# The first group of a hybrid recurrent step: weight tile by weight tile, or row by row over all six key tiles

### What is the reference?

```python
def mixer(h, s_gla, s_hgrn, w_in, ...):
    p = h @ w_in
    qa, ka, va, ga, lra, qb, fb, ib, gb = jnp.split(p.astype(jnp.float32), idx, axis=-1)
    ...
    log_alpha = jax.nn.log_sigmoid(lra @ w_a2 + b_a) / GATE_NORM
    ...
    f = lb + (1.0 - lb) * jax.nn.sigmoid(fb)
    kb = 1.0 - f
    ...
    # both head groups: S_t = diag(a_t) S_(t-1) + k_t v_t^T, o_t = S_t^T q_t

def trunk(x, ...):
    m, sa, sb = mixer(rmsnorm(x, norm_mix), ...)
    x = x + m
    x = x + swiglu(rmsnorm(x, norm_ffn), w1, w3, w2)
    return rmsnorm(x, norm_final), ...
```

### Which lines change?

The first group goes row by row over all six key tiles. Transfer `A0` brings row 0 of x and of weight unit 0, the new `B0` brings row 0 of units 1 and 2, and `A1` to `A7` bring a row of x with all three units; the `W` transfers are gone, and the bytes are the same in sum. `B0`, `A2` and `A4` are issued by ScalarE. ScalarE and VectorE split a row in three steps each: x, unit 0, units 1 and 2 together. TensorE runs 8 throwaway products instead of 13; tile sums for all eight rows stay open in six banks; unit 2 of the last two rows comes last, with the spreading of the scales between them, and the low-rank product stands behind the group instead of inside it. ScalarE reads the spread scales, and VectorE the gate columns, between the two halves of the second group's x. The space of the `A` transfers is given to later transfers once the low-rank product has run, as before.

```diff
@@ -75,9 +75,8 @@
 OWN_FIRST = [("Q", 0), ("Q", 1), ("Q", 2), ("V", 0), ("V", 1), ("V", 2), ("V", 3)]
 W2_PARTS = [(0, 8), (8, 8), (16, 6)]
 
-FIRST_K = 1
-A_WORDS = FIRST_K * (WIDE + 256)
-UNITS = [("A", i, A_WORDS) for i in range(KD // FIRST_K)] + [("W", 1, 2048), ("W", 2, 2048), ("R", 0, 3 * D)]
+FIRST = [("A", 0, WIDE + 256), ("B", 0, 512)] + [("A", k, WIDE + KC) for k in range(1, KD)]
+UNITS = FIRST + [("R", 0, 3 * D)]
 UNITS += [("X", i, KD // 2 * WIDE) for i in range(2)] + [("R", 1, 3 * D), ("X", 2, KD * NT[2]), ("R", 2, D)]
 UNITS += [(kind, i, 2048) for kind, i in OWN_FIRST]
 for _i in range(KD):
@@ -92,8 +91,10 @@
 UNITS += [("D", 3 * p + i, n * 256) for p in range(4) for i, (_, n) in enumerate(W2_PARTS)]
 U = {(k, i): u for u, (k, i, _) in enumerate(UNITS)}
 
-SPLIT = [U["W", 1], U["W", 2]] + [U["X", i] for i in range(3)] + [U["T", i] for i in range(KD)]
-FIRST_STEPS = 2 * FIRST_K
+SPLIT = [U["X", i] for i in range(3)] + [U["T", i] for i in range(KD)]
+FIRST_STEPS = 3
+ON_ACT = [U["B", 0], U["A", 2], U["A", 4]]
+
 
 OWN = [u for u, (kind, _, _) in enumerate(UNITS) if kind in "EQVGOFD"]
...
@@ -606,20 +610,18 @@
             def settle():
                 act.wait_ge(act_own, count)
 
-            def key_weight(i, k, src):
-
-                return nc.scalar.activation(res_hi[:, i, k], src, ACT.Copy, scale=pv[:, V_GMIX + k:V_GMIX + k + 1])
-
-            def first_parts(a):
-
-                act.wait_ge(*landed(U["A", a]))
-                x, w = first_views(a)
-                for e in range(FIRST_K):
-                    k = FIRST_K * a + e
-                    nc.scalar.activation(x0_hi[:, k], x[:, e], ACT.Copy).then_inc(first_hi, 1)
-                    if k == 0:
-                        act.wait_ge(pv_ld, 16)
-                    key_weight(0, k, w[:, e]).then_inc(first_hi, 1)
+            def first_parts(k):
+
+                act.wait_ge(*landed(U["A", k]))
+                first, both = first_weights(k)
+                nc.scalar.activation(x0_hi[:, k], first_x(k), ACT.Copy).then_inc(first_hi, 1)
+                if k == 0:
+                    act.wait_ge(pv_ld, 16)
+                g = pv[:, V_GMIX + k:V_GMIX + k + 1]
+                nc.scalar.activation(res_hi[:, 0, k], first, ACT.Copy, scale=g).then_inc(first_hi, 1)
+                if k == 0:
+                    act.wait_ge(*landed(U["B", 0]))
+                nc.scalar.activation(res_hi[:, 1:3, k], both, ACT.Copy, scale=g).then_inc(first_hi, 1)
 
             def split_hi(u, which=range(2)):
...
@@ -697,15 +691,15 @@
                 act.wait_ge(pe_tr, j + 1)
                 nc.scalar.activation(in_two(kt_hi, j), turned_place(j), ACT.Copy, scale=rst[:, j:j + 1]).then_inc(trh_act, 1)
 
+            for u in ON_ACT:
+                act.dma_start(raw_of(u), source(u)).then_inc(landed(u)[0], 16)
             act.dma_start(lr_raw[:], lowrank).then_inc(lr_ld, 16)
             act.preload_act_table_set(EXP_LN)
-            for a in range(KD // FIRST_K):
-                first_parts(a)
+            for k in range(KD):
+                first_parts(k)
             act.wait_ge(set_done, 1)
             act.wait_ge(lb_sub, 1)
             nc.scalar.activation(lbw[:, 1:3], lbw[:, 1:3], ACT.Exp).then_inc(lb_exp, 1)
-            split_hi(U["W", 1])
-            split_hi(U["W", 2])
 
             def spread_read(i):
@@ -764,8 +758,8 @@
 
             rows(0)
             split_x_hi(0)
+            spread_read(0)
             split_x_hi(1)
-            spread_read(0)
             act.wait_ge(wa2_ld, 16)
             nc.scalar.activation(wa_hi[:], wa2[:], ACT.Copy).then_inc(wa_act, 1)
...
 
...
+            def first_parts(k):
+
+                first, both = first_weights(k)
+                dve.wait_ge(first_hi, FIRST_STEPS * k + 1)
+                nc.vector.tensor_tensor(x0_lo[:, k], first_x(k), x0_hi[:, k].bitcast(F32), ALU.subtract).then_inc(first_lo, 1)
+                dve.wait_ge(first_hi, FIRST_STEPS * k + 2)
+                if k == 0:
+                    dve.wait_ge(pv_ld, 16)
+                g = pv[:, V_GMIX + k:V_GMIX + k + 1]
+                nc.vector.scalar_tensor_tensor(out=res_lo[:, 0, k], in0=first, scalar=g, in1=res_hi[:, 0, k].bitcast(F32),
+                                               op0=ALU.mult, op1=ALU.subtract).then_inc(first_lo, 1)
+                dve.wait_ge(first_hi, FIRST_STEPS * k + 3)
+                nc.vector.scalar_tensor_tensor(out=res_lo[:, 1:3, k], in0=both, scalar=g, in1=res_hi[:, 1:3, k].bitcast(F32),
+                                               op0=ALU.mult, op1=ALU.subtract).then_inc(first_lo, 1)
...
@@ -1102,8 +1078,8 @@
             dve.wait_ge(con_ld, 16)
             diagonals(0)
             split_lo(U["X", 0])
+            gate_columns(0)
             split_lo(U["X", 1])
-            gate_columns(0)
             dve.wait_ge(wa_act, 1)
             nc.vector.tensor_tensor(wa_lo[:], wa2[:], wa_hi[:].bitcast(F32), ALU.subtract).then_inc(wa_done, 1)
@@ -1420,26 +1396,27 @@
                 last.then_inc(pe_z, 1)
 
             pe.wait_ge(ones_set, 1)
-            warm(13)
-            for k in range(KD):
-                pe.wait_ge(first_lo, 2 * k + 2)
-                for s in range(2):
-                    key_tile(0, 0, s, ps[:, s], [k])
+            warm(8)
+
+            def first_tile(k, r):
+
+                pe.wait_ge(first_lo, FIRST_STEPS * k + (2 if r == 0 else 3))
+                for t in range(2):
+                    last = key_tile(0, r, t, ps[:, 2 * r + t], [k])
+                return last
+
+            for k in range(KD - 2):
+                for r in range(3):
+                    first_tile(k, r)
+            for k in (KD - 2, KD - 1):
+                for r in range(2):
+                    last = first_tile(k, r)
+            last.then_inc(pe_b, 1)
+            first_tile(KD - 2, 2)
+            spread_scales(0)
+            first_tile(KD - 1, 2).then_inc(pe_a, 1)
             pe.wait_ge(lr_done, 1)
             low_rank(0)
-            for half in range(2):
-                for k in range(KD // 2 * half, KD // 2 * (half + 1)):
-                    if k % (KD // 2) < KD // 2 - 1:
-                        pe.wait_ge(key_lo, half * (KD // 2 - 1) + k % (KD // 2) + 1)
-                    else:
-                        pe.wait_ge(lo_done, split_count(U["W", 1], half))
-                    for s in range(2):
-                        last = key_tile(0, 1, s, ps[:, 2 + s], [k])
-            last.then_inc(pe_b, 1)
```

More of the change, by code:

```diff
@@ L104 @@
 WK = RES + 2 * 3 * KD * 256
-EARLY = {("A", i): RAW + A_WORDS * i for i in range(KD // FIRST_K)}
-EARLY.update({("W", 1): RAW + KD // FIRST_K * A_WORDS, ("W", 2): XH + 6144, ("R", 0): WK + 2310, ("X", 0): KT, ("X", 1): KT + TILES * KC,
+EARLY = {("A", 0): RAW, ("B", 0): RAW + WIDE + 256, ("A", KD - 1): XH + 6144}
+EARLY.update({("A", k): RAW + (WIDE + KC) * k for k in range(1, KD - 1)})
+EARLY.update({("R", 0): WK + 2310, ("X", 0): KT, ("X", 1): KT + TILES * KC,
               ("R", 1): RAW, ("X", 2): RAW + 3 * D, ("R", 2): RAW + 4 * D})
@@ L305, in build @@
         set_done, lb_sub, lb_exp, lb_done = sem("set_done"), sem("lb_sub"), sem("lb_exp"), sem("lb_done")
-        key_hi, key_lo = sem("key_hi"), sem("key_lo")
         lr_ld, lr_done, wa_act, wa_done = sem("lr_ld"), sem("lr_done"), sem("wa_act"), sem("wa_done")
@@ L361, in parts @@
             kind, i, words = UNITS[u]
-            if kind == "W":
-                return [r[:, i].rearrange("p k n -> p (k n)") for r in (res_hi, res_lo)]
             return t_hi[i % 2][:], t_lo[i % 2][:]
@@ L387, in split_count, with first_x, first_weights @@
             return 2 * SPLIT.index(u) + half + 1
-        def first_views(a):
-            x, w = early["A", a][:, 0:FIRST_K * WIDE], early["A", a][:, FIRST_K * WIDE:]
-            return [v.rearrange("p (k n) -> p k n", k=FIRST_K) for v in (x, w)]
+        def first_x(k):
+            return early["A", k][:, 0:WIDE]
+        def first_weights(k):
+            both = early["B", 0][:] if k == 0 else early["A", k][:, WIDE + 256:]
+            return early["A", k][:, WIDE:WIDE + 256], both.rearrange("p (r n) -> p r n", r=2)
         def by_k(u, k):
@@ L415, in consumed @@
             kind, i, _ = UNITS[u]
-            if kind == "A":
+            if kind in "AB":
                 return first_lo, FIRST_STEPS * (i + 1)
@@ L433, in group_ps, with source @@
             return ps[:, b, 0:2 * TILE_W].rearrange("p (t n) -> p t n", t=2)[:, :, 0:N]
+        def source(u):
+            kind, i, _ = UNITS[u]
+            return (xstream if kind in "AXTR" else wstream)[kind + str(i)].rearrange("(p w) -> p w", p=P)
         @block.sync
@@ L440, in load @@
                     sp.wait_ge(*consumed(q))
-                    if UNITS[q][0] == "A":
+                    if UNITS[q][0] in "AB":
                         sp.wait_ge(*low_rank_read(0))
@@ L451, in load @@
                 sp.dma_start(raw_of(u), source(u)).then_inc(landed(u)[0], 16)
-            def source(u):
```

(30 more changed lines are left out.)

### What did one profiled run look like?

One profiled execution on the slowest core, in us unless ns is written; L12 is line 12 of the kernel. 1 busy time (PEld: TensorE's weight loads), 2 busy tenths in 40 slices (PEclk: granted clock), 3 DMA queues, 4 the chain that ended last, 5 costly groups with the idle time before them and its releaser, 6 DMA issues.

```text
span 363.2 us, 6507 instructions; the slowest of 8 cores (361.1 to 363.2 us)
## 1 busy us (share of the span) xinstructions
PE 356.7 (98%) x2854; PEld 347.1 (96%) x2854; DVE 125.7 (35%) x233; ACT 118.1 (33%) x211; POOL 42.1 (12%) x62
## 2 busy tenths in 40 slices
PE   8999999999999999999999999999999999999993
PEld 7989998999999999999999989999999999999993
DVE  2776779886575121313202223101121111200213
ACT  3677999937832323221111271320000000100000
POOL 0000500020169700000000200320000000000010
PEclk9999999999999999999989999999999999999999
DMA  7999514003566971250303999999999998789101
GB/s 183 328 326 334 206 53 180 0 2 117 206 199 184 266 248 51 82 145 0 118 0 108 285 322 334 320 320 318 312 308 273 286 271 293 235 285 271 70 0 61
DMA packets 13148, 71.74 MB, mean 198 GB/s; under 512 B 1600, under 2 KB 2240, under 8 KB 6848
## 3 DMA queue, kind: packets, MB, share of 16 engines
q1 hardware_dynamic: 12672, 70.34, 61.3%
q0 software_dynamic: 160, 0.79, 0.5%
q10 hardware_dynamic: 288, 0.20, 0.2%
HBM read 69.98 MB, written 1.34 MB: 196 GB/s over the span
## 4 chain that ended last, share of the span: by engine, by line
PE 98%; DVE 0%; ACT 0%; issue 0%; DVEq 0%; POOL 0%; POOLq 0%
PE ps L1698 22%; PE ps L1317 12%; PE ps L1318 12%; PE ps L1319 12%; PE ps L1348 11%; PE ps L1715 11%; PE ps L1670 4%; PE ps L1392 2%; PE ps L1541 2%; PE ps L1361 1%; PE ps L1551 1%; PE ps L1386 1%; PE ps L1635 1%; PE ps L1646 0%; PE ps L1597 0%; PE ps L1603 0%
## 5 line engine op out<-in xcount | busy, mean ns | idle before, releaser
L1698 PE MATMUL ps<-hx,slot 128*128 128x136 f32 x704 | 81.9, 279 | 0.0
L1698 PEld LDWEIGHTS ps<-hx,slot 128*128 128x128 f32 x704 | 81.7, 190 | 0.0
L1348 PE MATMUL ps<-hl,slot 128*128 128x136 f32 x352 | 42.1, 280 | 0.0
L1348 PEld LDWEIGHTS ps<-hl,slot 128*128 128x128 f32 x352 | 41.3, 190 | 0.2 <-issue 0.2
L1715 PE MATMUL ps<-hid,slot 128*128 128x136 f32 x352 | 40.9, 279 | 0.0
L1715 PEld LDWEIGHTS ps<-hid,slot 128*128 128x128 f32 x352 | 40.8, 190 | 0.0
L1317 PE MATMUL ps<-kt_hi,t_hi 128*128 128x384 f32 x112 | 39.0, 348 | 0.0
L1318 PE MATMUL ps<-kt_lo,t_hi 128*128 128x384 f32 x112 | 38.2, 341 | 0.0
L1319 PE MATMUL ps<-kt_hi,t_lo 128*128 128x384 f32 x112 | 38.1, 341 | 0.0
L1317 PE MATMUL ps<-x,res_hi 128*128 128x384 f32 x96 | 32.8, 341 | 0.0
L1280 DVE TENSOR_TENSOR uu<-ps,rso 128x544 f32<-128x544 f32 x11 | 8.0, 725 | 71.0 <-PE ps L1698 63.0
(11 more groups left out here) (252 smaller groups left out, 476.9 us busy)
## 6 DMA issues: line engine op xcount, KB each, us to landing
slot<-in_F SPq DMA_DIRECT2D x22, 1024.0 KB, 7.5
slot<-in_D SPq DMA_DIRECT2D x8, 1024.0 KB, 5.7
slot<-in_V SPq DMA_DIRECT2D x4, 1024.0 KB, 5.3
slot<-in_S SPq DMA_DIRECT2D x8, 512.0 KB, 5.2
slot<-in_G SPq DMA_DIRECT2D x4, 1024.0 KB, 9.6
slot<-in_O SPq DMA_DIRECT2D x4, 1024.0 KB, 17.3
slot<-in_T SPq DMA_DIRECT2D x8, 448.0 KB, 5.3
early_R<-in_R SPq DMA_DIRECT2D x2, 1536.0 KB, 18.1
```

Source lines behind the costliest of these rows:

```text
L1348: last = mm(tile_ps(name, t), w[:, k, P * t:P * (t + 1)], acts[:, k, :], start=k == 0, stop=k == KD - 1)
L1698: last = mm(ps[:, bank + 2 * e + t, 0:N], w[:, k, P * t:P * (t + 1)], hx[:, k], start=k == 0, stop=k == KD - 1)
```

### How long did it take before?

| | before |
|---|---|
| time, median of 3 runs | 365.13 us (365.04 to 365.34) |
| the profiled execution's own time | 365.06 us |
| span of its slowest core | 363.2 us |
| spans of its 8 cores | 361.1 to 363.2 us |
| TensorE (PE) busy | 356.7 us, 98% |
| VectorE (DVE) busy | 125.7 us, 35% |
| ScalarE (ACT) busy | 118.1 us, 33% |
| moved by DMA | 71.74 MB, mean 198 GB/s |

### What happened to the run time?

The edit cost 0.92% of the run time.

The kernel after takes 368.31 us (median of 4 runs, 367.99 to 369.54) beside 365.14 us (365.04 to 365.34) of the kernel before: 3.2 us slower, a ratio of 1.0092 with a 95% interval of 1.008 to 1.0104. The spans of its eight cores are 362.8 to 366.8 us; before they were 361.1 to 363.2 us.

The account below looks back on a forecast made before the run. It took the product engine, busy 98% of the span, as the bound: 3.0 us from the earlier start, about 1 us of stall, and both second-group limits giving 2 to 2.7 us. Forecast 363.0 us, range 361.9 to 364.4.

Parts of the forecast that it names:

- Eight throwaway products end near 6.5 us, the first row is ready by then, and this offers 3.0 us.: Kernel start: eight throwaway products take 5.3 us instead of 8.68, row 0's halves are ready at 6.5, saving 3.0 us.
- Rows 1 and 2 share what the queues move, land together near 9.6 us, and row 1 stalls TensorE by about 1 us.: First group's transfers: with 1.1 us of splits row 1 is ready at 10.7, wanted at 9.6; stall about 1 us.
- The 18 and 24 "products": First group: 18 per row, some 3.1 us at 0.17 us each; 24 after 32.87 us end the old group at 37.0.
- The first group's end and the gate columns give 2 to 2.7 us, and all behind follows TensorE.: Second group's start: first group ends at 34.0 to 35.0 instead of 37.0, gate columns at 34.3; gain 2 to 2.7 us.
- a gain of half a split (1.8 us): Before the gate columns: reordering takes away half of a 3.56 us split, so they end at 34.3 instead of 35.95 us.
- The transfer for the row sums that now waits for the low-rank product: Next rows' transfer for the row sums, now held until near 34 us; taken to be early enough, no cost given.
- The strongest other side, the clock falling after row 1's stall, 366.5 us: First group: row 1's stall soon after the shorter warm-up lowers the granted clock, time 366.5 us; chance of slower 0.08.

### Why was the prediction wrong?

The main cause of the slower time is the second queue. With `B0`, `A2` and `A4` issued by SyncE like the rest, and all else of the change in place, the kernel takes 364.9 us instead of 368.3 us, and the kernel before 365.3 us beside it; with `B0` alone left on ScalarE it takes 365.1 us. Issued by ScalarE, `A2` and `A4` ran beside `A0` and `A1`, and the second row was there at 12.2 us instead of 9.95 us (slowest core of the kernel after, same core with one queue).

- *Eight throwaway products end near 6.5 us, the first row is ready by then, and this offers 3.0 us.* The first half is right, 6.3 us. The second is wrong: I took the first row's readiness from the kernel before, where nothing runs beside the transfer. With two queues its first split began at 6.96 us instead of 4.96, and the first product at 8.53 us. With one queue it began at 6.80 us. The 3.0 us were also read from the slowest core alone: over eight cores the first product of the kernel before begins at 8.54 us, not 9.44, and that of the kernel after at 9.11 us, so the start came later instead of 3 us earlier.
- *Rows 1 and 2 share what the queues move, land together near 9.6 us, and row 1 stalls TensorE by about 1 us.* This step failed, and it carries the forecast's error. (The 18 and 24 "products" of that working are single matmuls; its times are right.) I took the engines to be shared evenly among rows 0 to 2, 1.77 MB, as if each queue held only what row 2 needs. On the slowest core `A2` landed at 8.2 us, after 1.62 MB, of which ScalarE's queue had moved 1.03; but `A1` landed only at 12.2 us, after 2.87 MB, where `A0`, `B0` and `A1` are 1.18 MB. The rest is `A2`, most of `A4` on ScalarE's queue, and some 0.45 MB of the rows behind `A1` on its own: a queue does not stop at the row that is wanted. The stall before row 1 was 1.90 us on this core, and one of 2.18 us stood before row 0, which my sum put at nothing. The kernel with `A4` alone moved back was not run, so how the loss divides between `A2` and `A4` stays open. The Trainium skill, page DMA: Bandwidth & Descriptors, section "Issuing engines are not separate DMA queues", says that what different engines issue runs on the same 16 DMA engines and interleaves. This case agrees: `A2` landed 4.0 us before `A1`, and one queue brings row 1 back by 2.3 us.
- *The first group's end and the gate columns give 2 to 2.7 us, and all behind follows TensorE.* Wrong even where the transfers are in order. With one queue TensorE was 1.14 us ahead of the kernel before behind the first tile of the second group (mean of the cores), but the spreading of the second group's scales began only 0.13 us earlier, at 53.99 us for 54.12. There TensorE waited 0.82 to 0.86 us for a chain on ScalarE and VectorE, from the first spreading over the gate columns, gate keys, scans and row sums to the diagonal of the scales. The kernel before hid this chain by a margin of 1.2 us (diagonal ready at 53.0 us, slowest core), and I had not looked at that next wait. The change used the margin up twice. The first spreading now stands behind 18 more matmuls (3.1 us) and only the low-rank product (1.5 us) has left its place ahead of it, so with one queue it came at 32.27 us for 31.70, though the first product came 1.2 us earlier. And with the reordering of the reads, which I counted as a gain of half a split (1.8 us), the four gate keys take 4.10 us and without it 2.76; GpSimd's work then lies beside nearly all of them, which fits but was not tried by itself. Undone on the kernel after, the reordering gave 1.1 us back; undone with one queue it gave nothing that the runs show, since TensorE then waited 0.81 us (mean) for the gate columns instead.
- *The transfer for the row sums that now waits for the low-rank product* was harmless, as said: ScalarE began these sums at 53.39 us without waiting for it.
- *The strongest other side, the clock falling after row 1's stall, 366.5 us*, did happen on three of the eight cores (in the profile; behind the first gap on two, behind row 1's on one), and cost the slowest 1.5 us. But I made the shorter warm-up its reason. With thirteen throwaway products and two queues the clock dipped as well, after a gap of 2.23 us, and the time was 368.9 us.

### What carries over to other kernels?

A second issuing queue adds little where the first one already keeps the DMA engines busy (here 184 GB/s for 166 in the first 8 us, mean of the cores); above all it changes the order of arrival. Put on it only what is wanted no later than what it runs beside, and work out a transfer's landing from everything that is in flight until then, not from the bytes that its consumer needs. And when a stage is to end earlier, find the next wait on the engines beside it, its margin (here 1.2 us), and whether the change itself moves the start of that chain or lengthens it, since the gain ends there. A reordering that fills an idle stretch of one engine can move a third engine's work on top of something else.

### What did the runs show of the hardware that was not expected?

- The granted clock fell after short waits, and not on every core alike. With thirteen throwaway products and two queues, core 5 had TensorE at work from 9.77 to 13.2 us, idle for 2.23 us, and then at 0.32 us from matmul to matmul, 1.2 GHz, until 18.5 us. On core 4 of the kernel after a gap of 1.90 us was followed by the same, on core 7 one of 1.96 us, on core 5 one of 2.98 us; core 1 stood idle for 2.97 us and then 1.24 us and kept 2.4 GHz. The length of the gap alone doesn't tell which core dips.
- Four VectorE operations of 128x384 took 4.10 us when GpSimd's elementwise work began 1.0 us ahead of them, and 2.76 us when it began 2.7 us ahead (core 4, one queue, changed and old order of the reads); one of them alone took 1.52 us, where the shortest takes 0.47 us. In the slower case three of the four began 0.06 us after an instruction of GpSimd had begun.
- With the same bytes in sum, the first 8 us moved 1.57 MB on two queues and 1.38 MB in the kernel before (core 4; 184 and 169 GB/s in the mean of the cores). The same larger rows on one queue moved 166 GB/s, so it was the second queue that moved a little more, and still the row that was wanted came later.
